# SyncE issues the experts' second matrices, in one stream with the first matrices

**Profiler page.** The page is one execution under the profiler, slowest core; times in us unless marked ns, Lnnn a source line. Parts: engine busy times, 40 slices in busy tenths (PEclk is TensorE's granted clock), DMA queues, the critical chain, the costliest instruction groups (busy, mean ns, idle before and its releaser), DMA issues. The chain is left out here.

```text
span 3833.6 us, 71460 instructions
## 1 busy us (share of the span) xinstructions
PE 3245.9 (85%) x26994; PEld 1894.4 (49%) x26995; DVE 1588.7 (41%) x3176; ACT 1025.5 (27%) x1624; POOL 629.9 (16%) x502
## 2 busy tenths in 40 slices
PE   6999968988974974999996699997994956999974
PEld 3555636888873541333332356656893532333321
DVE  3011125776775863222224521005774952232226
ACT  1000123223211211434342200114661202443332
POOL 0000024223230211000002000002841321000001
PEclk8999988999996977999998899998997977999987
DMA  8988331112115446999996332219726456999985
GB/s 284 333 312 289 122 141 69 43 50 74 43 39 169 167 153 255 387 385 411 419 416 262 115 89 72 77 56 213 197 62 187 136 215 239 412 419 411 420 349 215
DMA packets 238081, 834.12 MB, mean 218 GB/s; under 512 B 36158, under 2 KB 124496, under 8 KB 207529
## 3 DMA queue, kind: packets, MB, share of 16 engines
q1 hardware_dynamic: 178564, 486.47, 36.1%
q0 software_dynamic: 39696, 244.44, 16.0%
q10 hardware_dynamic: 19576, 99.73, 6.4%
HBM read 668.24 MB, written 166.56 MB: 218 GB/s over the span
## 5 line engine op out<-in xcount | busy, mean ns | idle before, releaser
L2242 PE MATMUL moe_ps_h<-experts_w_in,moe_xT 128*64 x1472 | 649.9, 599 | 34.9 <-DVE moe_lane L2386 16.7
L2245 PE MATMUL moe_ps_h<-moe_lane,moe_xT 128*64 128x512 f32 x1472 | 650.0, 600 | 0.0
L2242 PEld LDWEIGHTS moe_ps_h<-experts_w_in,moe_xT 128*64 128x64 f32 x1472 | 199.2, 138 | 442.2 <-issue 442.2
L2242 PE MATMUL moe_ps_y<-experts_w_out,moe_hT 128*64 x768 | 344.2, 602 | 17.5 <-ACT moe_lane L2320 17.5
L2245 PE MATMUL moe_ps_y<-moe_lane,moe_hT 128*64 128x512 f32 x768 | 344.2, 602 | 0.0
L2841 PE MATMUL qkv_ps<-qkv_hh,projections_wr 128*128 128x352 f32 (+1 forms) x1152 | 334.9, 453 | 2.6 <-DVE projections_x L2773 2.6
L2320 ACT ACTIVATE moe_lane<-experts_w_in 128x1024 f32 x190 | 200.0, 1055 | 487.1 <-PE moe_ps_x L2230 157.7
L2841 PEld LDWEIGHTS qkv_ps<-qkv_hh,projections_wr 128*128 128x128 f32 x1152 | 218.8, 190 | 115.4 <-DVE projections_x L2773 2.8
L2003 PE MATMUL post_ps_mm<-experts_w_in,experts_w_out 128*128 128x512 f32 x576 | 273.8, 633 | 0.0
L2386 DVE COPY moe_lane<-experts_w_in 128x1024 f32 x190 | 130.6, 691 | 333.4 <-PE moe_ps_y L2245 118.3
L3075 DVE CUSTOM_DVE_ANT_0 att_S<-att_ps_s,att_mk 128x128 f32<-128x128 f32 (+1 forms) x384 | 112.1, 348 | 314.0 <-PE att_ps_s L3152 314.0
(11 more groups left out here) (447 smaller groups left out, 5468.0 us busy)
## 6 DMA issues: line engine op xcount, KB each, us to landing
experts_w_in<-in_moe_w_in_dram SPq DMA_DIRECT2D x116, 2048.0 KB, 13.7
experts_w_out<-in_moe_w_out_dram POOLq DMA_DIRECT2D x58, 2048.0 KB, 13.4
moe_X<-t_xs_d ACTq DMA_DIRECT2D x52, 512.0 KB, 10.3
t_proj_d<-mix_ev POOLq DMA_DIRECT2D x48, 516.0 KB, 4.0
mix_aw<-in_ada_w_dram SPq DMA_DIRECT2D x24, 1024.0 KB, 7.4
experts_w_in<-in_moe_w_in_dram ACTq DMA_DIRECT2D x6, 4096.0 KB, 13.7
t_ysl_d<-moe_y ACTq DMA_DIRECT2D x48, 512.0 KB, 10.7
recurrence_lead<-t_proj_d SPq DMA_DIRECT2D x40, 516.0 KB, 6.3
```

The source lines that it names most:

```text
L2242: ins = pe.matmul(out[column(0), half], lhsT[:, k, column(0)], rhs, start=start and i == 0, stop=stop and i == 1)
L2245: ins = pe.matmul(out[column(1), half], lhsT[:, k, column(1)], lane[:, q % LANE, i], start=start and i == 0, stop=stop and i == 1)
```

**Old kernel.**

- time, median of 3: 3837.28 us (3827.24 to 3842.89)
- profiled execution, its own time: 3835.28 us
- span of the profiled execution: 3833.6 us
- TensorE (PE) busy: 3245.9 us (85%)
- VectorE / ScalarE / GpSimd busy: 41% / 27% / 16%
- `experts_w_in` halves, SyncE's queue: x116, 2048 KB each, 13.7 us to landing
- `experts_w_out`, Pool's queue: x58, 2048 KB each, 13.4 us to landing

**Task.**

```python
blk_exp = ...                        # expert of each block of slots
def expert_block(args):
    tok, e = args
    gt, up = jnp.split(x_pad[tok] @ w_in[e], 2, axis=-1)   # w_in[e]: 1024 x (512 gate + 512 up)
    return (jax.nn.silu(gt) * up) @ w_out[e]               # w_out[e]: 512 x 1024
y_slots = lax.map(expert_block, (slot_tok.reshape(n_blocks, blk), blk_exp))
...                                  # times gate weight, added up per token
```

**Change tried.** Pool's program is removed. SyncE issues the second matrix of expert e-1 (with its two register loads and its wait on `s_outd`) behind both halves of expert e's first matrix, and announces the second matrix of expert e-2 there. The waits' values and the buffers stay.

```diff
+                def second(e):
+
+                    if e >= RING:
+                        units_past, expert = past(sp, e - RING), at_position(sp, e)
+                        wait_at(sp, s_outd, units_past + 2, s_nil)
+                        E.load(sp, "w_out", e, s_wo, expert)
+                    if e:
+                        announce(sp, "w_out", s_wo, e - 1, s_out)
+
                 for e in range(NE):
                     if e == RING:
                         sp.wait_ge(s_k, 32)
...
                         E.load_half(sp, 1, e, s_wu[e % RING], expert)
                     if e:
                         announce(sp, "w_in", s_wu, e - 1, s_up)
+                        second(e - 1)
                 announce(sp, "w_in", s_wg, NE - 1, s_gate)
                 announce(sp, "w_in", s_wu, NE - 1, s_up)
-
-            @block.gpsimd
-            def _(pool):
-                for e in range(NE):
-                    if e == RING:
-                        pool.wait_ge(s_k, 32)
-                    if e >= RING:
-                        units_past, expert = past(pool, e - RING), at_position(pool, e)
-                        wait_at(pool, s_outd, units_past + 2, s_nil)
-                        E.load(pool, "w_out", e, s_wo, expert)
-                    if e:
-                        announce(pool, "w_out", s_wo, e - 1, s_out)
-                announce(pool, "w_out", s_wo, NE - 1, s_out)
+                second(NE - 1)
+                announce(sp, "w_out", s_wo, NE - 1, s_out)
```

**Estimate beforehand.** The prediction took TensorE and the DMA engines both to be full in the experts' stages. It added 37 us of TensorE stalls in the cycles, and zero for the stage's end, to 3837: about 3872 us, between 3842 and 3912.

**Outcome.** New time over old: 1.0238, so slower.

| | before | after |
|---|---|---|
| time, median | 3835.04 us (4 runs) | 3926.39 us (3918.6 to 3932.81, 4 runs) |
| ratio, 95% interval | | 1.0238 (1.0222 to 1.0254) |
| span of the profiled execution | 3833.6 us | 3919.9 us |
| expert stage of layer 0, first to last matmul | 562.5 us | 593.2 us |
| expert stage of layer 1 | 543.4 us | 600.3 us |

The change costs 91 us. The two expert stages grew by 30.6 and 56.9 us, 87.5 together; the profiled spans differ by 86.3 us, so next to nothing outside them moved.

The account below looks back on a forecast made before the run.

Parts of the forecast that it names:

- counted 37 us for it: Experts' stages: TensorE stands about 3.1 us per cycle, about six cycles in each of two layers, 37 us in all.
- The cycles: Experts' stages: Pool's issues repeat every 68 us, three blocks for four experts, one pair of experts ending in the same block.
- hardly anything to win: Experts' stages: TensorE and DMA engines both full; TensorE loses only about 16 us, near the end of layer 1.
- TensorE stands about 3.1 us once in a cycle: Experts' stages: a gate half's announcement follows a second matrix waiting for the block's end, so copies start late; about 3.1 us.
- the terms of the 3.1 us: Each cycle: transposes to issue 1.07 us, issue to issue 1.95, one copy 0.76; 3.8 us less 0.66 of transposes.
- the end of the stage was put at nothing: End of layer 1: the 16 us may shrink a little, late issues cost as much again; counted zero.
- 16 us that a longer cycle might give back: End of layer 1: TensorE's loss in two stretches at DMA share 1, which relieved DMA engines might shrink a little.
- The named way to end on the other side: SyncE issues much faster than Pool, stall under 1 us, matrices landing in order of need give back 16 us: 3828 us.

**Why the direction was right and the size was wrong.**

The change costs 91 us because SyncE carries out its stream in order, and the new order puts first halves and their announcements (the count that says a part has landed) behind a wait for the end of a block. With that wait alone put into SyncE's stream, and every second matrix still issued by Pool, the kernel took 3928.15 us, against 3839.4 us for the kernel before, timed beside it; the change took 3926.39 us against 3835.04 us. The prediction saw this cause and counted 37 us for it, where the expert stages lost 87.5 us. (Its sum, 3837 + 37, is 3874; it says 3872.)

Where the time went can be read from the starts of the blocks' last transposes, counted from the first gate product of each stage. The cycles end with the last block that has a short gap ahead of it.

| | before | after | lost by then |
|---|---|---|---|
| layer 0, to the last transposes of block 22 of 24 (the cycles) | 500.6 us | 525.5 us | 24.9 us |
| layer 0, to the end of the stage | 562.5 us | 593.2 us | 30.6 us |
| layer 1, to the last transposes of block 19 of 22 (the cycles) | 432.2 us | 464.3 us | 32.1 us |
| layer 1, to the end of the stage | 543.4 us | 600.3 us | 56.9 us |

So 57 us were lost in the cycles, for which 37 were counted, and 30.5 us in the last blocks, for which nothing was counted. Point by point:

- **That there was hardly anything to win** held. TensorE was busy for 49.68 of 50 us before, with DMA engines at a share of 0.99. With all weights in one queue, each second matrix issued one expert later and announcements made by Pool, the kernel took 3842.82 us, 0.15% more than before: the queue by itself is no gain, and costs next to nothing. The Trainium skill's page "DMA: Bandwidth & Descriptors", section "Issuing engines are not separate DMA queues", says that transfers run on the same 16 DMA engines whichever engine starts them; that run agrees, with 426 GB/s from one queue against 412 from two.
- **That TensorE stands about 3.1 us once in a cycle, because the announcement comes behind the block's end,** held. Eleven gaps of 3.33 to 3.73 us, 37.3 us in all, against 12 x 3.1 = 37 predicted. That the totals agree so closely is luck. There was one gap fewer and each was longer, and the terms of the 3.1 us miss both ways: from the transposes to the issue it was 0.58 us, not 1.07, and from issue to issue 1.72, not 1.95; the 0.73 us from there to the copy was left out, and from the copy's start to the first matmul it was 0.99 us, not 0.76. With announcements taken off SyncE, and its issues left in the change's order, these gaps were gone (3881.55 us). With the announcement alone put late, on Pool, they were back at 1.8 us each (3895.77 us). With two register loads moved ahead of the wait they were 2.2 us (3909.95 us).
- **The step that failed first: the end of the stage was put at nothing** ("there experts end in pairs and the late issues cost as much again; I count zero"). The prediction set 16 us that a longer cycle might give back against the late issues. The late issues cost more, and nothing came back. At the end of layer 1 the gaps before the last products add up to 41.9 us (14.16, 13.82, 13.93), against 16.8 us before: 25 us more, and 4 us more at the end of layer 0 (5.4 against 1.4). There it isn't the announcement alone. Two experts end in every block, so the second pair of halves is issued 1.7 us behind the second matrix that waited for the block's end, and lands some 11 us later with TensorE standing. Before, this stretch was limited by the DMA engines (share 1.00 and 1.01); behind the wait they were partly idle (share 0.79 in 50 us of it). With the wait for experts 25 to 31 alone the kernel took 47.4 us more than before, so the end is a cost of its own. With that for experts 3 to 24 alone it took 42.9 us more: its longer cycles left layer 1 27.3 us behind after the same block 19, and 27.8 us behind at the end of the stage, so they gave nothing back. How the end's 30 us split between late issues and late announcements stays open: with the announcement alone put late, it too had gaps of 10 to 16 us.
- **The step that was left out: the clock behind each gap.** The sum took a gap to cost its own length. After most gaps matmuls start 0.85 us apart in place of 0.43 until the clock is back: the granted clock was 0.93 in a window with such a gap and 1.00 in the one before it. Of TensorE's two levels, 1.2 and 2.4 GHz, the slow matmuls are a stretch at the lower. In the two stages 81 matmul pairs ran that slowly after the change and 27 before; 54 x 0.43 us is 23 us. Most of it lies in the cycles: of the 57 us lost there, 37.3 us are gaps, which leaves about 20. The Trainium skill's page "TensorE: Matmul & The Clock Gate", section "HAM oscillation — how this bites in real kernels", describes the same: a wait for data that comes round in every pass of a loop makes the first matmuls after it slow each time. The trace agrees nearly: in the cycles ten of eleven gaps are followed by three to seven slow pairs.

The account closes: 37 us in the cycles' gaps, 25 + 4 us in the gaps at the ends (less 1 us at the last product), 23 us of slow matmuls, 88 us in all; the two stages grew by 87.5 us.

The named way to end on the other side was a SyncE so quick that the stall is under 1 us, with the 16 us at the end given back by matrices that land in the order of need. It did not come: SyncE needs 1.72 us from one issue to the next, against Pool's 1.95 us. In the one order tried that left no gap in the cycles and cost next to nothing, second matrices one expert later, the end gained nothing either: 20.7 us of waits in layer 1 against 16.8 us before.

**What to carry to other kernels.**

Before two issue streams are joined, write down at what point of a block each wait ends, and put a wait only ahead of work whose own wait ends later; everything behind it, the announcement of data that has long landed too, inherits its lateness. Read the stretches apart: with the bare wait added, the lateness cost the gap and some slow matmuls where compute was the limit (43 us over 22 experts in each of two layers), and where transfers were the limit it left the DMA engines partly idle and cost as much again (47 us) in seven experts. A loss of a few microseconds on TensorE is worth more than its length if the clock falls behind it.

**What the runs showed of the hardware that was not expected.**

A gap need not be long to be followed by the lower clock. Of the gaps in the cycles, 2 of 11 at 1.8 us were followed by matmuls 0.85 us apart, 8 of 11 at 2.2 to 2.6 us, 9 of 11 at 2.76 to 3.15 us, and 10 of 11 at 3.33 to 3.73 us. So moving two register loads ahead of the wait, which shortened the gaps from 3.4 to 2.2 us, took away 12 us of gaps but only 12 of 81 slow matmul pairs, while with gaps of 1.8 us, where only the announcement was late, one cycle took 69.8 us (1702.54 to 1772.35), its gap and nothing more above the 68 us of before.
